# Paged attention: rotary keys on 32 partitions and one product per group; add and maximum in one instruction

## The chip, the cores and the metric

One core of a Trainium2 chip runs one program for a whole decoder layer. The metric is the device time of that program in microseconds. Three runs of the kernel before gave 2715.28, 2719.64 and 2720.17 us; the median is 2719.64.

## The reference

The layer has two mixers (retention and multi-head latent attention) over a prompt of 2048 positions and over 8 decode sequences of 8 new tokens. The change is in the latent attention of the decode sequences, which reads a paged cache of 4096 positions (32 pages of 128) per sequence:

```python
s_past = (jnp.einsum('bthc,bkc->bhtk', q_lat, past_lat)      # c = 256 latent values
          + jnp.einsum('bthr,bkr->bhtk', q_pe, past_pe))     # r = 32 rotary values
s_new  = ...                                                 # the same against the 8 new keys, causal mask
p = jax.nn.softmax(jnp.concatenate([s_past, s_new], axis=-1) * scale, axis=-1)
o_lat = einsum('bhtk,bkc->bthc', p[..., :P], past_lat) + einsum('bhtk,bkc->bthc', p[..., P:], c_kv)
```

Eight heads and eight tokens make 64 query rows per sequence. All is float32; the kernel splits each operand of a product into a high half (rounded to fp32r) and a low half (the remainder) and adds the products of the halves.

## The kernel before

The program runs stage by stage: the projections and retention (`front`), the decode attention (`decode`), the prompt's attention (`attend`) and the output (`merge`). `decode` calls `latent_queries` (L1131), which builds the query operand `qall`, and `attend_paged` (L1201), which the change is about. The engines run five separate instruction lists, written out by hand, and meet at semaphores.

`attend_paged` works on groups of G = 4 pages, 512 keys. A sequence is 8 groups and a ninth, short one with its 8 new keys; there are 72 groups in all, numbered t. In its turn t each engine does, in the order of its list:

- TensorE: `turn(t+1)` transposes a group's keys into PSUM, banks 0 and 1 for the two latent halves (L1487, four transposes each) and bank 2 for the rotary values of all four pages at once (L1490, 128 columns = 4 pages x 32 values). There is one set of these banks. Half c of a group may be turned when VectorE has read that half of the group before (semaphore `ltl`). Then `turn_probs` (L1526) for the group ten turns back, `scores(t)` (L1510 for the latent halves, L1514 for the rotary part), and `values` (L1539) for the group eleven turns back.
- ScalarE: `keys_high(t+1)` copies the key banks to fp32r, first latent half, rotary part (L1327), second latent half (L1328); then the high half of the probabilities (L1346), the exponentials (L1337), and `low_rows(t)` (L1354), a copy of the lower 64 rows of the scores.
- VectorE: `keys_low(t+1)` subtracts to get the low halves, first latent half, rotary part (L1385), second latent half (L1386); it waits for ScalarE's second latent copy before the last two. Then the high half of the values (L1395), the low half of the probabilities (L1406), and `whole(t)`: it adds the upper 64 rows and the low rows of the scores (L1416) and takes the maximum of the sum (L1423).
- GpSimd: the low half of the values (L1309).

The stationary operand of a score product, `qb`, has 128 columns: 64 queries' high halves and 64 low halves, so one product yields both row blocks. For the rotary part `qb` has four blocks (index 2 to 5), of which block 2 + k is zero outside partitions 32k to 32k + 31: this picks page k out of the transposed tile, whose partitions hold four pages. Hence eight products per group, for four pages and two halves of the keys, each with 128 rows and 128 columns.

Of the kernel before, what the change touches and what calls it, by code (L numbers as in the profile page):

```python
# [8 lines left out]
F32 = mybir.dt.float32  # L9
F32R = mybir.dt.float32r  # L10
# [6 lines left out]
P = 128  # L17
# [1113 lines left out]
def latent_queries(nc, T, qall):  # L1131


    with ExitStack() as ctx:
# [20 lines left out]

        @block.gpsimd
        def _(g):
            g.memset(qall[:, 2:6].bitcast(F32), 0.0).then_inc(nil, 1)

        @block.scalar  # L1160
        def _(a):
# [6 lines left out]
        @block.vector  # L1168
        def _(v):
            v.wait_ge(loaded, 64)  # L1170
            v.wait_ge(nil, 1)
            for j in range(4):
                for x in range(2):
                    v.tensor_copy(by_seq(qall[32 * j:32 * j + 32, 2 + j, :, 64 * x:64 * x + 64]),
                                  qs[x][NOPE:QD].bitcast(F32).rearrange("p h (b t) -> p h b t", b=DEC_B)).then_inc(q_pe, 1)
            v.wait_ge(hi, 1)
            v.tensor_tensor(ukt_lo[:].rearrange("p h c -> p (h c)"), bk[0:NOPE, 0:4].rearrange("p k n -> p (k n)"),
                            ukt_hi[:].rearrange("p h c -> p (h c)").bitcast(F32), ALU.subtract).then_inc(lo, 1)
            for c in range(2):
                v.wait_ge(q_hi, c + 1)  # L1180
                v.tensor_tensor(by_seq(qall[:, c, :, 64:128]), bk[:, 4 + c].rearrange("p (h b t) -> p h b t", h=NH, b=DEC_B),
                                by_seq(qall[:, c, :, 0:64].bitcast(F32)), ALU.subtract).then_inc(q_lo, 1)
# [18 lines left out]
def attend_paged(nc, T, qall, ol):  # L1201
# [4 lines left out]
    with ExitStack() as ctx:  # L1206
# [2 lines left out]
        hide = sb("p_hide", [NS, DEC_T])  # L1209
        lat, pe = sb("p_lat", [P, 2, N_PAGES, KL]), sb("p_pe", [P, 2, N_PAGES, ROPE])  # L1210
        lat_n, pe_n = sb("p_lat_n", [DEC_T, 2, KL]), sb("p_pe_n", [DEC_T, 2, ROPE])
        qb = [sb(f"p_qb{u}", [P, 6, P], F32R) for u in range(2)]
        lt = [[sb(f"p_lt{x}{u}", [P, 2, W], F32R) for x in range(2)] for u in range(2)]
        rt = [[sb(f"p_rt{x}{u}", [P, PAGE], F32R) for x in range(2)] for u in range(2)]
        low_q = sb("p_low_q", [NS, 2, W])
        sc = sb("p_sc", [NS, 2, PAST + DEC_T])
        mx, m1, nm = sb("p_mx", [NS, 2, NG + 1]), sb("p_m1", [NS, 1]), sb("p_nm", [NS, 2])
# [10 lines left out]

        groups = "qk low sa mxs ex tp pth ptl nh nl pv".split()
        seqs = "qc red nm den rcp dg of oc rs fin".split()

        halves = "tq lth ltl".split()
        S = {x: sem("p_" + x) for x in groups + seqs + halves}
# [80 lines left out]
        def _(a):  # L1316
            a.wait_ge(consts, 32)

            def keys_high(b, u, j):
                w, n = keys(j)  # L1320
                s = parity(u, j)
                rr, rw = (P, PAGE) if j < NG else (ROPE, DEC_T)
                grp(a, "qk", b, j - 2)
                for c in range(2):
                    half(a, "tq", b, j, c)
                    if c:
                        a.activation(rt[s][0][0:rr, 0:rw], bk[0:rr, 2, 0:rw], ACT.Copy)  # L1327
                    a.activation(lt[s][0][:, c, 0:w], bk[:, c, 0:w], ACT.Copy).then_inc(S["lth"], 1)  # L1328

            def exps(b, u, j):  # L1330
# [42 lines left out]
        def _(v):  # L1373
# [4 lines left out]
            def keys_low(b, u, j):  # L1378
                w, n = keys(j)
                s = parity(u, j)  # L1380
                rr, rw = (P, PAGE) if j < NG else (ROPE, DEC_T)
                for c in range(2):
                    half(v, "lth", b, j, c)
                    if c:
                        v.tensor_tensor(rt[s][1][0:rr, 0:rw], bk[0:rr, 2, 0:rw], rt[s][0][0:rr, 0:rw].bitcast(F32), ALU.subtract)  # L1385
                    v.tensor_tensor(lt[s][1][:, c, 0:w], bk[:, c, 0:w], lt[s][0][:, c, 0:w].bitcast(F32), ALU.subtract).then_inc(S["ltl"], 1)  # L1386

            def values_high(b, u, j):
# [20 lines left out]
            def whole(b, u, j):  # L1409
                w, n = keys(j)  # L1410
                s = parity(u, j)
                grp(v, "low", b, j)
                grp(v, "ex", b - 2, j)
                dst = sc[:, u, j * W:j * W + w]
                if j < NG:
                    v.tensor_tensor(dst, bk[0:NS, 3 + s, 0:w], low_q[:, s, 0:w], ALU.add).then_inc(S["sa"], 1)  # L1416
                else:
                    v.tensor_tensor(dst, bk[0:NS, 3 + s, 0:w], low_q[:, s, 0:w], ALU.add).then_inc(masked, 1)
                    v.wait_ge(masked, b + 1)
                    v.tensor_tensor(dst, dst, hide[:], ALU.add).then_inc(S["sa"], 1)  # L1420
                grp(v, "sa", b, j)
                seq(v, "red", b - 2)
                v.tensor_reduce(mx[:, u, j:j + 1], dst, AX.X, ALU.max).then_inc(S["mxs"], 1)  # L1423
                if j == NG:
                    grp(v, "mxs", b, NG)
                    seq(v, "nm", b - 1)
                    v.tensor_reduce(m1[:], mx[:, u], AX.X, ALU.max).then_inc(S["red"], 1)
                    seq(v, "red", b)
                    grp(v, "ex", b - 2, NG)
                    v.tensor_scalar(nm[:, u:u + 1], m1[:], -SCALE, None, ALU.mult).then_inc(S["nm"], 1)  # L1430
# [43 lines left out]
        def _(p):  # L1474
# [3 lines left out]
            def turn(b, u, j):  # L1478
# [3 lines left out]
                if j < NG:  # L1482
                    for c in range(2):
                        if c:
                            half(p, "ltl", b, j - 1, 1)
                        for k in range(G):
                            i = p.transpose(bk[:, c, k * PAGE:(k + 1) * PAGE], lat[:, u, j * G + k, c * P:(c + 1) * P], ident[:])  # L1487
                        if not c:
                            i.then_inc(S["tq"], 1)
                    i = p.transpose(bk[:, 2, 0:PAGE], pe[:, u, j * G:(j + 1) * G].rearrange("p k r -> p (k r)"), ident[:])  # L1490
                else:
                    half(p, "ltl", b, j - 1, 1)
                    p.sem_inc(passed, 1)
                    for c in range(2):
                        i = p.transpose(bk[:, c, 0:DEC_T], lat_n[:, u, c * P:(c + 1) * P], ident[0:DEC_T, 0:DEC_T])
                        if not c:
                            i.then_inc(S["tq"], 1)
                    i = p.transpose(bk[0:ROPE, 2, 0:DEC_T], pe_n[:, u], ident[0:DEC_T, 0:DEC_T])
                i.then_inc(S["tq"], 1)

            def scores(b, u, j):
# [6 lines left out]
                for c in range(2):  # L1508
                    for x in range(2):
                        p.matmul(out[:, 0:w], qb[u][:, c], lt[s][x][:, c, 0:w], start=(c + x == 0), stop=False)  # L1510
                for k in range(n):
                    rows, rw = (P, PAGE) if j < NG else (ROPE, DEC_T)
                    for x in range(2):
                        i = p.matmul(out[:, k * PAGE:k * PAGE + rw], qb[u][0:rows, 2 + k], rt[s][x][0:rows, 0:rw],  # L1514
                                     start=False, stop=(k == n - 1 and x == 1))
                i.then_inc(S["qk"], 1)

            def turn_probs(b, u, j):
                w, n = keys(j)
# [102 lines left out]
def decode(nc, T):  # L1622
    with ExitStack() as ctx:
        sb, _, _ = kit(nc, ctx)
        ol = sb("ol", [P, 2, NH, NS])
        with ExitStack() as inner:
            qall = inner.enter_context(nc.sbuf_tensor("qall", [P, 6, DEC_B, P], F32R))
            latent_queries(nc, T, qall)
            attend_paged(nc, T, qall, ol)
        latent_values(nc, T, ol)  # L1630
# [628 lines left out]
```

## Time and profile before

| | |
|---|---|
| median of three runs | 2719.64 us |
| the profiled execution | 2721.65 us |
| its span | 2719.9 us |
| TensorE busy, share of span | 2543.8 us, 94% |
| VectorE busy | 1462.3 us, 54% |
| ScalarE busy | 1082.5 us, 40% |
| GpSimd busy | 580.2 us, 21% |
| mean granted clock of TensorE | 0.963 |
| paged attention | about 1372 to 1697 us |

PE is TensorE's matmul, PEld its weight load, DVE is VectorE, ACT ScalarE, POOL GpSimd. The time of a matmul in the profile is partly modelled and matmuls overlap, so the spacing of their starts says more than their durations. L12 is line 12 of the kernel. A tile named p_... belongs to the paged attention, a_, m_ and d_ to the stage before it, q_ and qall to the building of the queries.

### The profile page before, as it was taken

The numbers are of one execution on the slowest core, as the hardware profiler recorded it, in microseconds if no ns is written. First come the engines' busy times: TensorE is split into PE (matmuls) and PEld (weight loads), VectorE is DVE, ScalarE is ACT, GpSimd is POOL, SyncE is SP. The second block draws the span as 40 slices with busy tenths as digits, with TensorE's granted clock in tenths as the row PEclk, the third lists the DMA queues.
The fourth block names the chain that finished last, engine by engine and source line by source line (L and its number), as shares of the span: only waits on it lengthen the run. The fifth ranks groups of instructions, "written<-read, shape, count | busy, mean of one in ns | idle before, by whom it ended". The sixth has DMA issues, their size and how long they took to land. (4 is left out here: it accounts for less than half of the span.)

```text
span 2719.9 us, 44356 instructions
## 1 busy us (share of the span) xinstructions
PE 2543.8 (94%) x15981; PEld 2257.6 (83%) x15981; DVE 1462.3 (54%) x2772; ACT 1082.5 (40%) x2351; POOL 580.2 (21%) x446
## 2 busy tenths in 40 slices
PE   6999999999999999999789998499999997899998
PEld 6999987788878887788678887488888886799987
DVE  3345543355434554355368887288888885323232
ACT  3234331234313433233256664177777774211111
POOL 0023212124002320124115555130000000232322
PEclk9999999999999999999889998599999998899999
DMA  6677765778667876567344340632333202443431
GB/s 178 190 192 219 207 203 166 201 213 228 207 197 199 225 214 184 155 179 205 106 176 131 124 132 1 162 80 70 79 69 82 69 15 87 155 155 125 158 120 56
DMA packets 470443, 402.20 MB, mean 148 GB/s; under 512 B 50577, under 2 KB 419346, under 8 KB 463058
## 3 DMA queue, kind: packets, MB, share of 16 engines
q1 hardware_dynamic: 466690, 386.51, 50.2%
q10 hardware_dynamic: 2384, 8.65, 0.9%
q0 software_dynamic: 1152, 4.19, 0.5%
q8 instruction: 129, 2.11, 0.3%
q14 instruction: 88, 0.72, 0.1%
HBM read 297.82 MB, written 139.18 MB: 161 GB/s over the span
## 5 line engine op out<-in xcount | busy, mean ns | idle before, releaser
L66 PE MATMUL a_bank<-a_h_hi,a_w_hi 128*128 128x512 f32 (+3 forms) x1680 | 608.8, 362 | 20.8 <-DVE a_w_lo L755 15.8
L68 PE MATMUL a_bank<-a_h_hi,a_w_lo 128*128 128x512 f32 (+3 forms) x1680 | 596.4, 355 | 0.0
L67 PE MATMUL a_bank<-a_h_lo,a_w_hi 128*128 128x512 f32 (+3 forms) x1680 | 596.3, 355 | 0.0
L66 PEld LDWEIGHTS a_bank<-a_h_hi,a_w_hi 128*128 128x128 f32 (+1 forms) x1680 | 315.9, 188 | 67.8 <-DVE a_w_lo L755 19.0
L68 PEld LDWEIGHTS a_bank<-a_h_hi,a_w_lo 128*128 128x128 f32 (+1 forms) x1680 | 315.4, 188 | 44.3
L572 ACT ACTIVATE a_w_hi<-a_w_raw 128x1024 fp32r<-128x1024 f32 x168 | 175.0, 1043 | 436.7 <-PE a_bank L68 278.1
L67 PEld LDWEIGHTS a_bank<-a_h_lo,a_w_hi 128*128 128x128 f32 (+1 forms) x1680 | 316.1, 188 | 38.8
L755 DVE TENSOR_TENSOR a_w_lo<-a_w_raw,a_w_hi 128x1024 fp32r<-128x1024 f32 x168 | 205.7, 1225 | 207.5 <-ACT a_w_hi L572 207.5
L1802 DVE TENSOR_TENSOR t_pt<-t_bank,t_pt 128x512 fp32r<-128x512 f32 (+3 forms) x320 | 195.0, 610 | 73.0 <-ACT t_pt L1754 70.5
L1754 ACT ACTIVATE t_pt<-t_bank 128x512 fp32r<-128x512 f32 (+3 forms) x320 | 171.2, 536 | 134.8 <-PE t_bank L1889 134.2
L1767 ACT ACTIVATE t_prob<-t_bank,t_nm 128x512 f32<-128x512 f32 (+3 forms) x320 | 197.1, 628 | 37.3 <-DVE t_nm L1819 36.3
L1812 DVE TENSOR_REDUCE t_mx<-t_bank 128x1 f32<-128x512 f32 (+3 forms) x320 | 192.2, 604 | 36.4 <-PE t_bank L1881 28.7
L1900 PE MATMUL t_bank<-t_pt,t_vt 128*128 128x256 f32 x1088 | 190.1, 299 | 7.5 <-DVE t_pt L1802 6.3
L1309 POOL TENSOR_TENSOR p_nat<-p_lat,p_nat 128x1024 fp32r<-128x1024 f32 x64 | 152.2, 2378 | 152.9 <-DVE p_nat L1395 152.9
L1889 PE MATMUL t_bank<-t_ident,t_prob 128*128 128x128 f32 x1088 | 172.5, 274 | 0.2 <-DVE t_pt L1802 0.2
L768 DVE COPY a_zo<-a_bank 128x512 f32<-128x512 f32 (+2 forms) x90 | 53.7, 597 | 216.9 <-PE a_bank L68 216.9
L1900 PEld LDWEIGHTS t_bank<-t_pt,t_vt 128*128 128x128 f32 x1088 | 146.1, 189 | 28.0 <-DVE t_pt L1802 22.6
L66 PE MATMUL t_bank<-t_kt,t_qt 96*128 96x512 f32 (+3 forms) x320 | 133.1, 416 | 32.1 <-DMA t_vt<-between_VS 30.6
L1889 PEld LDWEIGHTS t_bank<-t_ident,t_prob 128*128 128x128 f32 x1088 | 129.5, 141 | 17.6 <-issue 0.7
L493 POOL TENSOR_TENSOR m_zs<-m_zs,m_sin 128x1024 f32<-128x1024 f32 (+1 forms) x17 | 39.5, 2325 | 409.0 <-DMA m_cs<-in_cs_pe 409.0
L67 PE MATMUL t_bank<-t_kt,t_qt 96*128 96x512 f32 (+3 forms) x320 | 118.2, 369 | 0.0
L68 PE MATMUL t_bank<-t_kt,t_qt 96*128 96x512 f32 (+3 forms) x320 | 118.1, 369 | 0.0
(322 smaller groups left out, 5327.2 us busy)
## 6 DMA issues: line engine op xcount, KB each, us to landing
a_w_raw<-in_w_in SPq DMA_DIRECT2D x164, 512.0 KB, 4.4
between_zT<-a_zo SPq DMA_DIRECT2D x164, 256.0 KB, 3.7
between_LAT<-in_lat_pool SPq DMA_DIRECT2D x256, 128.0 KB, 2.5
p_lat<-between_LAT SPq DMA_DIRECT2D x64, 512.0 KB, 3.1
y_mg<-between_zT SPq DMA_DIRECT2D x112, 128.0 KB, 2.5
t_qt<-between_QT SPq DMA_DIRECT2D x16, 768.0 KB, 12.6
a_x<-in_x_prompt SPq DMA_DIRECT2D x16, 512.0 KB, 5.6
m_zt<-between_zT SPq DMA_DIRECT2D x16, 512.0 KB, 4.5
```

Of the source, the lines that this page charges most:

```text
L66: pe.matmul(out, lh, rh, start=start, stop=False)
L67: pe.matmul(out, lh, rl, start=False, stop=False)
L68: return pe.matmul(out, ll, rh, start=False, stop=stop)
L572: a.activation(w_hi[:, i % 2, :, 0:m], w_raw[:, i % 2, :, 0:m], ACT.Copy).then_inc(w_his, 1)
L755: v.tensor_tensor(w_lo[:, i % 2, :, 0:m], w_raw[:, i % 2, :, 0:m], w_hi[:, i % 2, :, 0:m].bitcast(F32), ALU.subtract).then_inc(w_los, 1)
L1309: g.tensor_tensor(nat[t % 3][1][0:rows, 0:n], src, nat[t % 3][0][0:rows, 0:n].bitcast(F32), ALU.subtract).then_inc(S["nl"], 1)
L1754: a.activation(pt[:, c % 4, 0:n, 0], bk[:, 5 + c % 2, 0:n * P].rearrange("p (m q) -> p m q", q=P), ACT.Copy).then_inc(S["hi"], 1)
L1767: a.activation(prob[:, s, j, 0:n], bk[:, j, 0:n], ACT.Exp, bias=nm[:, s, e:e + 1], scale=SCALE, accum_out=total[:, s, j:j + 1]).then_inc(S ...
L1802: v.tensor_tensor(pt[:, c % 4, 0:n, 1], bk[:, 5 + c % 2, 0:n * P].rearrange("p (m q) -> p m q", q=P), pt[:, c % 4, 0:n, 0].bitcast(F32), A ...
L1812: v.tensor_reduce(mx[:, s, j:j + 1], bk[:, j, 0:n * P], AX.X, ALU.max).then_inc(S["mxs"], 1)
L1889: i = p.transpose(bk[:, 5 + c % 2, m * P:(m + 1) * P], prob[:, g % 2, j, m * P:(m + 1) * P], ident[:])
L1900: i = p.matmul(bk[:, 7, 2 * P * e:2 * P * (e + 1)], vt[u][:, k0 + m], pt[:, c % 4, m].rearrange("p x q -> p (x q)"), start=(k0 + m == 0), ...
```

## The change

The rotary keys of a group are transposed page by page, each of four transposes giving 32 partitions x 128 keys in bank 2. ScalarE copies the 32 x 512 result to partitions 0 to 31 of a tile `rt`, VectorE writes the remainder to partitions 32 to 63 of the same tile. The queries' rotary block stands twice in `qb[:, 2]`, on partitions 0 to 31 and 32 to 63, so that one product with 64 rows and 512 columns gives both halves. Blocks 3 to 5 of `qb` and `qall` go. In `whole`, a full group's addition and maximum become one `tensor_tensor_reduce`; the short group keeps its separate instructions.

```diff
-            g.memset(qall[:, 2:6].bitcast(F32), 0.0).then_inc(nil, 1)
+            g.memset(qall[:, 2].bitcast(F32), 0.0).then_inc(nil, 1)
...
-            for j in range(4):
+            for j in range(2):
                 for x in range(2):
-                    v.tensor_copy(by_seq(qall[32 * j:32 * j + 32, 2 + j, :, 64 * x:64 * x + 64]),
+                    v.tensor_copy(by_seq(qall[32 * j:32 * j + 32, 2, :, 64 * x:64 * x + 64]),
...
-        qb = [sb(f"p_qb{u}", [P, 6, P], F32R) for u in range(2)]
+        qb = [sb(f"p_qb{u}", [P, 3, P], F32R) for u in range(2)]
-        rt = [[sb(f"p_rt{x}{u}", [P, PAGE], F32R) for x in range(2)] for u in range(2)]
+        rt = [sb(f"p_rt{u}", [2 * ROPE, W], F32R) for u in range(2)]
...
-                        a.activation(rt[s][0][0:rr, 0:rw], bk[0:rr, 2, 0:rw], ACT.Copy)
+                        a.activation(rt[s][0:ROPE, 0:w], bk[0:ROPE, 2, 0:w], ACT.Copy)
...
-                        v.tensor_tensor(rt[s][1][0:rr, 0:rw], bk[0:rr, 2, 0:rw], rt[s][0][0:rr, 0:rw].bitcast(F32), ALU.subtract)
+                        v.tensor_tensor(rt[s][ROPE:2 * ROPE, 0:w], bk[0:ROPE, 2, 0:w], rt[s][0:ROPE, 0:w].bitcast(F32), ALU.subtract)
...
-                    v.tensor_tensor(dst, bk[0:NS, 3 + s, 0:w], low_q[:, s, 0:w], ALU.add).then_inc(S["sa"], 1)
+                    seq(v, "red", b - 2)
+                    v.tensor_tensor_reduce(dst, bk[0:NS, 3 + s, 0:w], low_q[:, s, 0:w], 1.0, -3e38, ALU.add, ALU.max,
+                                           mx[:, u, j:j + 1]).then_inc(S["sa"], 1)
...
-                grp(v, "sa", b, j)
-                seq(v, "red", b - 2)
-                v.tensor_reduce(mx[:, u, j:j + 1], dst, AX.X, ALU.max).then_inc(S["mxs"], 1)
                 if j == NG:
-                    grp(v, "mxs", b, NG)
+                    grp(v, "sa", b, j)
+                    seq(v, "red", b - 2)
+                    v.tensor_reduce(mx[:, u, j:j + 1], dst, AX.X, ALU.max).then_inc(S["mxs"], 1)
+                    seq(v, "mxs", b)
...
-                    i = p.transpose(bk[:, 2, 0:PAGE], pe[:, u, j * G:(j + 1) * G].rearrange("p k r -> p (k r)"), ident[:])
+                    for k in range(G):
+                        i = p.transpose(bk[0:ROPE, 2, k * PAGE:(k + 1) * PAGE], pe[:, u, j * G + k], ident[:])
...
-                for k in range(n):
-                    rows, rw = (P, PAGE) if j < NG else (ROPE, DEC_T)
-                    for x in range(2):
-                        i = p.matmul(out[:, k * PAGE:k * PAGE + rw], qb[u][0:rows, 2 + k], rt[s][x][0:rows, 0:rw],
-                                     start=False, stop=(k == n - 1 and x == 1))
-                i.then_inc(S["qk"], 1)
+                p.matmul(out[:, 0:w], qb[u][0:2 * ROPE, 2], rt[s][:, 0:w], start=False, stop=True).then_inc(S["qk"], 1)
```

## Rows read from the trace of the kernel before

**Rows 1.** The page, part 1: busy time, share and count of each engine.
```profile
PE 2543.8 (94%) x15981; PEld 2257.6 (83%) x15981; DVE 1462.3 (54%) x2772; ACT 1082.5 (40%) x2351; POOL 580.2 (21%) x446
```

**Rows 2.** Busy time by stretch: start:end, length, engines, granted clock, DMA share, GB/s.
```profile
1410.00:1650.00 240.00, 239.49 (x1792) 214.25 (x1790) 213.60 (x459) 152.57 (x411) 126.74 (x58) 1.00 0.37 120
...
1380.00:1396.00 16.00, 15.72 (x115) 13.97 (x114) 13.57 (x25) 9.93 (x21) 0.00 (x0) 1.00 0.97 363
```

**Rows 3.** Waits from 1415 to 1650 us: total, times, longest.
```profile
DVE p_sc L1416 <- ACT p_low_q L1354: 16.9, 42, 0.9
PEld p_bank L1526 <- issue: 8.4, 50, 0.2
```

**Rows 4.** Timeline of TensorE, one step: start us, us, line, form, count.
```profile
1500.84 1.04 PE L1487 MATMUL p_bank<-p_ident,p_lat 128*128 128x128 f32 x8
1501.71 0.27 PE L1490 MATMUL p_bank<-p_ident,p_pe 128*128 128x128 f32 x1
1501.91 0.46 PE L1526 MATMUL p_bank<-p_ident,p_prob 64*128 64x64 f32 x4
1502.30 1.19 PE L1510 MATMUL p_bank<-p_lt,p_qb 128*128 128x512 f32 x4
1503.33 1.00 PE L1514 MATMUL p_bank<-p_rt,p_qb 128*128 128x128 f32 x8
1504.17 1.17 PE L1539 MATMUL p_bank<-p_nat,p_pt 128*128 128x256 f32 x8
1505.18 0.27 PE L1487 MATMUL p_bank<-p_ident,p_lat 128*128 128x128 f32 x1
```

**Rows 5.** Timeline, earlier stage: transposes with 96 and 32 columns.
```profile
194.03 1.03 PE L1055 MATMUL a_bank<-a_ident,m_qs 128*96 128x128 f32 x8
...
551.94 0.27 PE L1046 MATMUL a_bank<-a_ident,m_ke 128*32 128x128 f32 x1
```

**Rows 6.** Timeline, earlier stage: products around a change of rows.
```profile
494.36 0.39 PE L67 MATMUL a_bank<-a_h_lo,a_w_hi 128*128 128x512 f32 x1
494.58 0.39 PE L68 MATMUL a_bank<-a_h_hi,a_w_lo 128*128 128x512 f32 x1
494.90 0.48 PE L1091 MATMUL a_bank<-m_am,d_ones 64*128 64x256 f32 x1
...
413.58 0.50 PE L66 MATMUL a_bank<-m_vs,m_kt_hi 64*128 64x512 f32 x1
413.92 0.51 PE L67 MATMUL a_bank<-m_vs,m_kt_hi 64*128 64x512 f32 x1
```

**Rows 7.** Timeline of VectorE in the step of rows 4, with idle time before.
```profile
1500.66 0.68 DVE L1416 TENSOR_TENSOR p_sc<-p_bank,p_low_q 64x512 f32<-64x512 f32 x1 [0.36 <-ACT p_low_q L1354]
...
1502.17 0.69 DVE L1386 TENSOR_TENSOR p_lt<-p_bank,p_lt 128x512 fp32r<-128x512 f32 x1
...
1502.82 0.29 DVE L1385 TENSOR_TENSOR p_rt<-p_bank,p_rt 128x128 fp32r<-128x128 f32 x1
```

**Rows 8.** Timeline at the start of the stage, before any values are due.
```profile
1380.48 1.07 PE L1487 MATMUL p_bank<-p_ident,p_lat 128*128 128x128 f32 x8
...
1384.15 0.42 PEld L1487 LDWEIGHTS p_bank<-p_ident,p_lat 128*128 128x128 f32 x4 [0.38 <-DVE p_lt L1386]
...
1384.96 0.28 ACT L1327 ACTIVATE p_rt<-p_bank 128x128 fp32r<-128x128 f32 x1 [0.25 <-PE p_bank L1490]
...
1399.22 0.26 PE L1495 MATMUL p_bank<-p_ident,p_lat_n 8*128 8x8 f32 x2 [0.45 <-DVE p_lt L1386]
...
1404.65 1.45 PE L1487 MATMUL p_bank<-p_ident,p_lat 128*128 128x128 f32 x8 [1.52 <-DVE p_lt L1386]
```

**Rows 9.** Timeline of VectorE: copies to 32 partitions, in pairs.
```profile
1345.17 0.75 DVE L1174 CAST qall<-q_qs 32x512 fp32r<-32x512 f32 x2 [19.14 <-DMA q_qs<-between_QS]
...
1345.95 0.42 DVE L1174 CAST qall<-q_qs 32x512 fp32r<-32x512 f32 x1
1345.95 0.75 DVE L1174 CAST qall<-q_qs 32x512 fp32r<-32x512 f32 x2
```

More of the change, by code:

```diff
@@ L1224, in attend_paged @@
         bk = ps("p_bank", [P, 8, 512])
-        groups = "qk low sa mxs ex tp pth ptl nh nl pv".split()
-        seqs = "qc red nm den rcp dg of oc rs fin".split()
+        groups = "qk low sa ex tp pth ptl nh nl pv".split()
+        seqs = "qc mxs red nm den rcp dg of oc rs fin".split()
         halves = "tq lth ltl".split()
@@ L1321, in keys_high @@
                 s = parity(u, j)
-                rr, rw = (P, PAGE) if j < NG else (ROPE, DEC_T)
                 grp(a, "qk", b, j - 2)
@@ L1380, in keys_low @@
                 s = parity(u, j)
-                rr, rw = (P, PAGE) if j < NG else (ROPE, DEC_T)
                 for c in range(2):
@@ L1626, in decode @@
         with ExitStack() as inner:
-            qall = inner.enter_context(nc.sbuf_tensor("qall", [P, 6, DEC_B, P], F32R))
+            qall = inner.enter_context(nc.sbuf_tensor("qall", [P, 3, DEC_B, P], F32R))
             latent_queries(nc, T, qall)
```

## The prediction

> **What bounds the kernel now.** The page first: TensorE is busy 94% of the span, VectorE 54%, ScalarE 40% [rows 1]. That is a mean over stages, and the edits lie in one of them, paged attention, from about 1372 to 1697 us. The stretches of that stage come next [rows 2]: from 1410 to 1650 us TensorE is busy 239.5 of 240 us at a granted clock of 1.00 (2.4 GHz), VectorE 213.6, ScalarE 152.6. A busy TensorE can still be one that waits, so the waits of the same stretch decide [rows 3]: VectorE waits 16.9 us in all for ScalarE's copy of the low rows, and TensorE's only entry is 8.4 us of "issue" at L1526, 0.17 us each, which waits for nobody. One step of it [rows 4] then shows what TensorE spends 4.345 us on (1500.84 to 1505.18, one group of four pages): 8 latent transposes and 1 rotary transpose 0.109 us apart, 4 transposes of probabilities, 4 score products of 512 columns, 8 rotary products of 128 columns (1503.33 to 1504.17, 0.84 us, 0.105 each), 8 value products (1.01 us). No gap is left. So the stage runs at TensorE's order of issue, and an edit pays through the starts of its matmuls; what VectorE saves is worth nothing while it has its wait of 0.36 us a step [rows 7].
>
> **TensorE, the rotary transposes.** One transpose of 128 columns becomes four of 32 columns. No row shows four of those in a row. Bounds: eight transposes with 96 columns take 1.03 us, as eight with 128 columns do in 1.04 us [rows 4, 5], so the number of columns did not matter between 96 and 128, and the one transpose with 32 columns has the same 0.27 us as the others [rows 5]: upper end 0.109 each. Lower end: the spacing of the probability transposes, which move 64 columns, 0.08 (the four end after 0.46 us, the last of them lasts 0.22, three spacings lie before it [rows 4]). The new ones still move 128 columns of the identity, as those of rows 5, so I take 0.109: three more are +0.33 us a step (low end +0.21).
>
> **TensorE, the rotary products.** Eight products with 128 rows become one with 64 rows and 512 columns. The obvious count, 8 x 0.105 against 0.23 for one of 512 columns, says -0.6 us. But the rows show a price for changing the number of rows. Nine transposes at 0.109 from 1500.84 end at 1501.82, and L1526, which has 64 rows, starts at 1501.91: 0.09 late [rows 4]. Back again: the last of its four starts at 1502.15, 0.08 behind the one before, and the 128-row product starts at 1502.30, 0.07 more than that. In the earlier stage a 512-column product is followed 0.22 later by one with 128 rows and 0.32 later by one with 64 [rows 6]. The first 64-row product then takes 0.34 to its successor instead of 0.23, since its weights could not be loaded ahead [rows 6]. So: last L1510 to rotary product 0.32, the product with its exposed load 0.34, the change back 0.09, and at the first value product, which then loads late too, something between 0 and the 0.11 that it costs there; I take 0.05. Together 0.80. Today the same stretch is 0.236 + 0.84 = 1.08. Saved: 0.28 us (0.43 if both loads stay hidden, 0.20 if the value product loses its whole load and the change back costs 0.02 more).
> Net for a full step: +0.33 - 0.28 = +0.05 us. Of about 55 full steps after the start that is +2.8. In 7 of them the scores stand ahead of the small value products of 8 rows, where the change is paid today already: 0.14 less each, -1.0. In the 8 short steps one small product of two goes, one spacing of 0.1 each by those above: -0.8. Sum of the steady part +1.0 us; its ends are +0.21 - 0.43 = -0.22 and +0.33 - 0.20 = +0.13 a step, -14 and +8 us over 64.
>
> **VectorE.** The remainder of the rotary keys goes from 128x128 (0.29 us) to 32x512. Instructions on 64 partitions with 512 elements take 0.68 [rows 7], as those on 128 do, so I take 0.68: +0.39; the low end is 0.29, should only the total count. Its output now starts at partition 32. Two copies to the same partitions start 0.33 apart (0.75 for both, 0.42 for one); the next pair, on other partitions, starts 0.78 after, so that this spacing is 0.45 [rows 9]: 0.1 more at each change, +0.2. Adding (0.68) and reducing (0.68, 1.51 us from the add's start to the next subtraction [rows 7]) become one instruction. None like it is in the trace: at least 0.68, one pass; at most 1.51, both passes with the present gap. I take 0.68 to 0.9, one pass and the writing out of the maximum, since both of today's passes run at the same rate. VectorE's own work is then 0.65 + 0.69 + 0.69 + 0.60 + 0.42 + 0.8 = 3.85 us of 4.40, less than today's 3.99 (4.35 less 0.36). It hides behind TensorE; without that cover the saving would be 0.1 us a step.
> A rule of the Trainium skill speaks against this edit: Vector Engine (DVE) Microarchitecture Reference, "7. Points that are easy to get wrong", has the family of instructions with an accumulator at half throughput when both sources come from SBUF and are not bf16. Here one source is in PSUM; by the rule as it stands nothing is lost, and were it to hold here too, rival C is the result.
>
> **ScalarE.** Its rotary copy goes from 0.28 to that of 32x512, 0.6 as for 64x512: +0.33 of 4.40, with 1.5 us idle [rows 2]. Hidden in the steady part, but it lies in a chain of its own, next.
>
> **The chain through the key bank.** The bank of transposed keys exists once. The second half of a group may be transposed only when VectorE has read the one before; ScalarE then copies the rotary part, then the second latent half, and VectorE waits for that last copy before both of its subtractions. At the start of the stage this chain is visible: TensorE waits for VectorE at 1384.15 (0.38 us), 1399.22 and 1404.65, and ScalarE for the rotary transpose at 1384.96 [rows 8]. From 1380.48 to 1399.22 six steps take 3.12 each, with TensorE nearly full [rows 2] and now and then late. Afterwards the chain is: wait seen 0.06, eight transposes to the last start 0.82 (0.055 of it the load after the wait), its duration 0.27, to ScalarE 0.03, rotary copy 0.48 to the next start, latent copy 0.60, to VectorE 0.03, 0.69 to the next start and 0.68: 3.66 us. That is under 4.40, so it does nothing in the steady part, and above 3.12. Six steps from the second group on: the short step starts at 1380.48 + 0.44 + 6 x 3.66 = 1402.9 instead of 1399.22, +3.6. The short step gains 0.3, the product's saving. Of the next two full steps the first holds the wait of 1.52 us [rows 8]; both take 3.3 now and go to about 3.6 or 3.7: +0.8. Sum +4.1 us. In the 7 later sequences the full step beside the short one, the shortest of all, comes near this chain: I put 0.1 each, an estimate, +0.7.
> Bounds: 0.3 (nothing but TensorE's +0.05) and, with a whole load and the instruction at 1.5 us in the way, 6.
>
> **At nothing.** The query prologue copies 4 blocks instead of 8 (1.55 us less) while TensorE transposes weights beside it and ScalarE waits for those; the fill on GpSimd shrinks ahead of the arrival of the queries. The copy of queries for each sequence is half as long, on VectorE, which has room. The waits on the maxima disappear from a queue that is not late. No DMA is added or moved. The end of the stage runs at GpSimd's subtractions, untouched.
>
> **Sum.** +1.0 + 4.1 + 0.7 = +5.8 us. The profiled execution took 2721.65 us for a span of 2719.9; 2.0 more than the median shown. 2721.65 + 5.8 = 2727.45, in terms of the median 2719.64 + 5.8 = 2725.4.
>
> **Rivals.**
> A, the above: TensorE breaks even, the start pays. 2725.4, own range 2721 to 2730.
> B, the 32-column transposes come cheaper, or the single product hides its load. For: no row shows four of 32 columns in a row, nor one 64-row product by itself. Against: 96 columns at the 0.109 of 128. With 0.07 each a step is 0.16 shorter than in A: 64 x 0.16 = 10 us less, 2715; half of that gives 2720.
> The Trainium skill says so: TensorE: Matmul & The Clock Gate, "LDWEIGHTS (loading the stationary operand)", makes a load's time go with its columns. By it 32 columns save three quarters of each load; the trace has no gain from 128 to 96.
> C, the fused instruction needs two passes, 1.45 us. VectorE's work becomes 4.50 us a step and with some 0.05 for the hand-overs it sets the step instead of TensorE's 4.40: +0.15 x 55 = 8 on top of A, 2734. It decides from 1.35 us on. For: no row of it; against: TensorE's work still leaves 0.5 us.
> D, the start is not slowed, since data or TensorE fill it: 2721.5. For: TensorE was busy 15.7 of 16 us there [rows 2]. Against: the waits of rows 8.
> That the edit does not do what it says I leave out: every removed matmul is plain in the diff.
>
> **Chances.** A 0.45, B 0.25, C 0.10, D 0.20. Less than 0.2% (5.4 us) is no difference that a measurement of this kernel can tell. A is above it in most of its range (0.38) and below in 0.07; B is half faster, half the same; C slower; D the same. Faster 0.12, same 0.40, slower 0.48. The predicted time is A's, 2725.4; the range reaches into B and C: 2716 to 2733.
>
> **What would show it.** The steady turn-to-turn time 4.40 instead of 4.345, with 12 transposes 0.109 apart, 0.32 ahead of the rotary product and 0.43 behind. At the start 3.66 from turn to turn, with TensorE's wait for VectorE grown to 0.7. One fused instruction of 0.7 to 0.9 us and a VectorE that waits about 0.5 us a step. It is wrong if the four small transposes take under 0.3 us, if the rotary product is followed within 0.3, if TensorE shows waits for VectorE between 1420 and 1650, or if the start keeps its 3.12.

## The result and the profile after

The changed kernel takes 2730.97 us (median of five runs, 2730.16 to 2733.76), the kernel before, run beside it, 2715.30 (five runs, 2715.18 to 2720.17). The ratio is 1.0053, 95% interval 1.0039 to 1.0068: slower by 0.53%, about 14 us, where +5.8 us was forecast (the two medians are 15.7 apart). The profiled execution took 2730.17 us for a span of 2728.4.

The page and the stretches of the stage after, beside [rows 1, 2]; the columns are those of [rows 1, 2]. First the page's part 1:

```profile
PE 2543.3 (93%) x15717; PEld 2217.1 (81%) x15717; DVE 1462.1 (54%) x2768; ACT 1109.3 (41%) x2351; POOL 578.0 (21%) x446
```

Then busy time by stretch:

```profile
1380.00:1396.00 16.00, 13.46 (x79) 9.31 (x77) 11.08 (x23) 9.60 (x18) 0.00 (x0) 1.00 0.57 214
1410.00:1650.00 240.00, 234.47 (x1526) 178.50 (x1525) 208.50 (x443) 167.81 (x397) 121.98 (x57) 1.00 0.37 119
```

TensorE was busy 239.49 of 240 us before; now it idles 5.5, at the same clock. At the start of the stage it idles 2.5 of 16 us, against 0.3. The waits from 1415 to 1650 us (total, times, longest) name some of it:

```profile
DVE p_rt L1383 <- ACT p_lt L1327: 18.1, 34, 0.6
PEld p_bank L1512 <- issue: 17.5, 48, 0.4
PEld p_bank L1487 <- DVE p_lt L1384: 4.9, 6, 0.8
PE p_bank L1487 <- DVE p_lt L1384: 3.5, 6, 0.6
```

The last two lines have no counterpart in [rows 3]: six times in this stretch, once a sequence, TensorE waits for VectorE.

Where the time went, from the two profiled executions. A turn is the start of a group's first latent transpose. The stage is taken from its first turn to the first product of the values' tail.

| us | before | after | difference |
|---|---|---|---|
| whole stage | 326.14 | 340.03 | +13.9 |
| start, to the third sequence's first turn | 65.30 | 71.20 | +5.9 |
| each of the five sequences in the middle | 37.65 | 39.00 | +1.35 (x5 = 6.75) |
| last sequence, to its short group | 34.14 | 35.50 | +1.36 |
| tail | 38.48 | 38.34 | -0.1 |
| after the stage | 1021.2 | 1022.3 | +1.1 |

(The stage began 6.5 us earlier in the profiled execution after, at 1366.07 against 1372.53. The first copy of the queries, which waits for a DMA, began at 1338.65 against 1345.17, also 6.5 earlier, so the DMA moved the stage and not the shorter copies; spans of the two profiles are not subtracted.)

The nine turn-to-turn times of a sequence in the middle, in order:

| | 1 | 2 | 3 | 4 | 5 | 6 | 7 | 8 | 9 |
|---|---|---|---|---|---|---|---|---|---|
| before | 3.37 | 4.11 | 3.86 | 5.35 | 4.35 | 4.34 | 4.35 | 4.43 | 3.51 |
| after | 3.58 | 4.24 | 3.78 | 6.18 | 4.40 | 4.40 | 4.40 | 4.49 | 3.51 |

The undisturbed steps 5 to 8 grew by the 0.05 us forecast. The fourth grew by 0.83 us in each of the last six sequences, 5.0 us, and no term of the sum stood for it beyond the 0.05 of every step. (The expectations below call it the sixth step; it is this fourth interval.)

TensorE's timeline of one undisturbed step after, beside [rows 4]:

```profile
1502.87 1.03 PE L1487 MATMUL p_bank<-p_ident,p_lat 128*128 128x128 f32 x8
1503.74 0.60 PE L1491 MATMUL p_bank<-p_ident,p_pe 128*32 128x128 f32 x4
1504.27 0.46 PE L1522 MATMUL p_bank<-p_ident,p_prob 64*128 64x64 f32 x4
1504.65 1.20 PE L1511 MATMUL p_bank<-p_lt,p_qb 128*128 128x512 f32 x4
1505.78 0.50 PE L1512 MATMUL p_bank<-p_rt,p_qb 64*128 64x512 f32 x1
1506.21 1.21 PE L1535 MATMUL p_bank<-p_nat,p_pt 128*128 128x256 f32 x8
1507.27 0.93 PE L1487 MATMUL p_bank<-p_ident,p_lat 128*128 128x128 f32 x7
```

Turn to turn 1502.87 to 1507.27, 4.40. The four small transposes (L1491) last 0.60 in all with 0.27 each, so they start 0.11 apart. The rotary product (L1512) starts at 1505.78, and the value products at 1506.21, 0.43 later.

Groups of instructions from 1415 to 1650 us, shapes apart (count | busy, mean ns of one | idle before):

```profile
L1415 DVE CUSTOM_DVE_ANT_0 p_sc<-p_bank,p_low_q 64x512 f32<-64x512 f32 x49 | 32.9, 672 | 0.0
L1383 DVE TENSOR_TENSOR p_rt<-p_bank,p_rt 32x512 fp32r<-32x512 f32 x48 | 32.7, 680 | 19.3 <-ACT p_lt L1327 18.1
L1491 PEld LDWEIGHTS p_bank<-p_ident,p_pe 128*32 128x32 f32 x192 | 18.6, 97 | 1.7
L1512 PEld LDWEIGHTS p_bank<-p_rt,p_qb 64*128 64x128 f32 x54 | 9.9, 183 | 17.6 <-issue 17.5
L1441 DVE TENSOR_SCALAR p_dg<-p_ident,p_rinv 64x64 f32<-64x64 f32 x6 | 8.9, 1479 | 0.2
L1415 DVE DVE_READ_ACCUMULATOR2_ANT p_mx<- 64x1 f32 x48 | 3.6, 74 | 0.0
```

The fused instruction is one pass, 0.672 us, and 0.074 for reading its maximum out: rival C, which had it at two passes, has fallen. The row to stop at is L1441, `inverse`'s multiplication of a 64x64 identity: 1.48 us for 64 columns. The timeline around it, all engines, leads to the fourth interval:

```profile
1445.61 2.38 POOL L1309 TENSOR_TENSOR p_nat<-p_lat,p_nat 128x1024 fp32r<-128x1024 f32 x1 [3.37 <-DVE p_nat L1393]
...
1446.36 0.15 DVE L1438 RECIPROCAL p_rinv<-p_den 64x1 f32<-64x1 f32 x1
...
1446.55 1.48 DVE L1441 TENSOR_SCALAR p_dg<-p_ident,p_rinv 64x64 f32<-64x64 f32 x1
...
1447.96 0.67 DVE L1384 TENSOR_TENSOR p_lt<-p_bank,p_lt 128x512 fp32r<-128x512 f32 x1
...
1448.66 0.68 DVE L1383 TENSOR_TENSOR p_rt<-p_bank,p_rt 32x512 fp32r<-32x512 f32 x1
...
1449.36 0.69 DVE L1384 TENSOR_TENSOR p_lt<-p_bank,p_lt 128x512 fp32r<-128x512 f32 x1
...
1450.10 0.33 PE L1487 MATMUL p_bank<-p_ident,p_lat 128*128 128x128 f32 x1 [0.57 <-DVE p_lt L1384]
```

And the same place in the kernel before:

```profile
1444.75 2.38 POOL L1309 TENSOR_TENSOR p_nat<-p_lat,p_nat 128x1024 fp32r<-128x1024 f32 x1 [2.83 <-DVE p_nat L1395]
...
1446.81 0.37 DVE L1441 TENSOR_SCALAR p_dg<-p_ident,p_rinv 64x64 f32<-64x64 f32 x1
1447.11 0.67 DVE L1386 TENSOR_TENSOR p_lt<-p_bank,p_lt 128x512 fp32r<-128x512 f32 x1
...
1447.90 0.67 DVE L1386 TENSOR_TENSOR p_lt<-p_bank,p_lt 128x512 fp32r<-128x512 f32 x1
...
1452.56 0.60 PE L1548 MATMUL p_bank<-p_fold,p_oc 128*128 128x64 f32 x4
1453.09 0.43 PE L1550 MATMUL p_bank<-p_dg,p_ones 64*128 64x64 f32 x2
```

In both, p_dg ends within 0.05 us of the end of GpSimd's subtraction (1447.99 after, 1447.13 before). Before, it began 0.32 us ahead of that end and lasted 0.37; after, 1.44 us ahead and 1.48. Two parts make up the 1.12 us between them, as two runs below show: the fused instruction brings VectorE to p_dg 0.70 earlier (1.02 us ahead of GpSimd's end with that edit alone), and the rotary edit lets GpSimd begin 0.42 later (0.74 ahead with that alone), since it is released by VectorE's own cast L1393. So the 0.7 us that the fused instruction saves are spent standing still, and then the rotary subtraction, now 0.68 instead of 0.27, puts VectorE late for the key bank. Before, its last subtraction of the group ended at 1448.57 and TensorE began to write that bank again at 1449.65, 1.1 us later; after, TensorE was due at about 1449.37 and had to wait until 1450.10. The interval was a us longer than its neighbours before as well, but not by a wait: it holds the six products of the finished sequence's result (L1548, L1550; 1452.56 to 1453.45), and TensorE is never idle in it.

### The profile page after: what moved, and what is told of

Read it like the earlier page. It is cut to its first block and busy times, and to the rows that moved or that the text cites. A ratio compares the mean times of both kernels' runs of the same rounds, so it can differ in the third digit from the quotient of the medians.

```text
span 2728.4 us, 43775 instructions
## 1 busy us (share of the span) xinstructions
PE 2543.3 (93%) x15717; PEld 2217.1 (81%) x15717; DVE 1462.1 (54%) x2768; ACT 1109.3 (41%) x2351; POOL 578.0 (21%) x446
```

## The experiments

Theory: three costs add up: the 64-row product on TensorE (+0.05 a step), the longer chain through the key bank at the start, and `inverse` on VectorE in the fourth interval. Rivals: the fused instruction is what costs; or the border steps grow from TensorE's order alone. Medians are set against the kernel before on the same chip (2715.75 us beside the first four runs, 2719.32 beside the next four, 2718.57 beside the last two). "Per sequence" is one of the five in the middle, from the profiled execution.

| run | ratio to before, 95% | stage | start | per sequence | fourth interval |
|---|---|---|---|---|---|
| before | | 326.14 | 65.30 | 37.65 | 5.35 |
| after | 1.0053 (1.0039 to 1.0068) | 340.03 | 71.20 | 39.00 | 6.18 |
| e1_rotary_only | 1.0065 (1.0051 to 1.0079) | 343.90 | 74.03 | 39.00 | 6.19 |
| e2_fused_only | 0.9981 (0.9972 to 0.9991) | 321.51 | 61.90 | 37.65 | 5.35 |
| e3_inverse_early | 1.0056 (1.0041 to 1.0071) | 340.17 | 73.46 | 38.50 | 5.71 |
| e4_128_rows | 1.0009 (0.9996 to 1.0021) | 329.37 | 71.09 | 37.02 | 6.00 |
| e12_dg_on_scalar | 1.0044 (1.0026 to 1.0062) | 336.31 | 71.82 | 38.19 | 5.41 |
| e8_rotary_middle | 1.0006 (0.9995 to 1.0016) | 325.95 | 62.16 | 38.05 | 5.59 |
| e9_128_rows_middle | 0.9945 (0.9930 to 0.9960) | 309.56 | 58.32 | 35.85 | 5.95 |
| e11_all_act | 0.9915 (0.9899 to 0.9932) | 301.57 | 58.01 | 34.81 | 5.03 |
| e13_old_rotary_best | 0.9979 (0.9969 to 0.9989) | 322.32 | 61.92 | 37.65 | 5.35 |
| e16_64_rows_best | 0.9991 (0.9982 to 1.0001) | 322.41 | 61.52 | 37.85 | 5.39 |

**The rotary edit alone.** The changed kernel with addition and reduction separate again.

```diff
-                    v.tensor_tensor_reduce(dst, bk[0:NS, 3 + s, 0:w], low_q[:, s, 0:w], 1.0, -3e38, ALU.add, ALU.max,
-                                           mx[:, u, j:j + 1]).then_inc(S["sa"], 1)
+                    v.tensor_tensor(dst, bk[0:NS, 3 + s, 0:w], low_q[:, s, 0:w], ALU.add).then_inc(S["sa"], 1)
+                    grp(v, "sa", b, j)
+                    v.tensor_reduce(mx[:, u, j:j + 1], dst, AX.X, ALU.max)
```

> The rotary change alone; addition and maximum stay two instructions. Theory 1 (TensorE's order of issue sets the step; the third part of the loss comes from the small scaling p_dg on VectorE, which in the changed kernel stands still until GpSimd's subtraction ends, 1.48 us instead of 0.37, because the fused instruction brings it 0.7 us earlier): full steps stay at 4.40 us, p_dg lasts 0.6 to 0.9 us, the sixth step of a sequence falls from 6.2 to about 5.4, the start keeps its 3.67; 5 to 6 us faster than the changed kernel, about 2725. Rival (the fused instruction is what pays, its removal loads VectorE): slower than the changed kernel, VectorE then waits for nobody and steps grow over 4.45.

Measured: 2736.30 us. Every interval within a middle sequence is that of the changed kernel to 0.01 us, the fourth too (6.19). So the rotary edit carries the whole steady loss. The reduction's 0.7 us is made up by p_dg, which now begins 0.74 us ahead of GpSimd's end and lasts 0.78 instead of 1.48. The shorter p_dg was expected; that the interval would fall to 5.4 with it was not borne out, since p_dg ends with GpSimd's subtraction whenever it begins. The start is 2.8 us longer than after; part of that is a lower clock, below.

**The fused instruction alone**, on the kernel before (the `tensor_tensor_reduce` of the diff and nothing of the rotary keys).

> The kernel before with the fused addition and maximum alone. Theory 1: full steps stay at 4.345 us, since TensorE sets them; p_dg is brought forward under GpSimd's subtraction and lasts over 1 us, but VectorE has 1 us of slack there, so no more than 1 us in all either way: the time of before. Rival (VectorE's saving is worth something): steps under 4.34, 2 to 5 us faster. Other rival (the fused instruction by itself costs the 0.85 us a sequence): 6 us slower.

Measured: 2711.18 us, faster by 0.19%. Within a sequence nothing moves; the stage gains 4.6 us, 3.4 of them at the start, where a step takes 2.77 us against 2.88 and 3.17 by turns: [rows 8] show that start waiting for VectorE. "At nothing" was right for the steady part and wrong there. The rival that the fused instruction costs has fallen.

**The inverse one step later in the order**, between the key bank's subtractions and the values' cast (`t - LAG - 1` instead of `t - LAG`), where GpSimd is not running.

```diff
+                b = ended(t - LAG - 1)
+                if b is not None:
+                    inverse(b, b % 2)
...
-                b = ended(t - LAG)
-                if b is not None:
-                    inverse(b, b % 2)
```

> The changed kernel with the three small instructions of inverse() (sum, reciprocal, p_dg) moved in VectorE's list, one step later and ahead of the copy that starts GpSimd's subtraction, so that GpSimd is idle when p_dg runs. Theory 1: p_dg 0.25 us, the sixth step 5.4 instead of 6.2, 7 x 0.8 = 5 to 6 us faster than the changed kernel. Rival (the sixth step is long for another cause, the result's products or the chain through the key bank): p_dg short, the step still 6.2, no gain.

Measured: 2731.82 us, no gain within the interval where 5 to 6 us were expected; per sequence 0.50 us shorter. The timeline shows the multiplication at its own length, and who is late in its place:

```profile
1452.84 0.25 DVE L1441 TENSOR_SCALAR p_dg<-p_ident,p_rinv 64x64 f32<-64x64 f32 x1
1453.01 0.68 DVE L1393 CAST p_nat<-p_lat 128x1024 fp32r<-128x1024 f32 x1
...
1453.61 0.41 DVE L1404 TENSOR_TENSOR p_pt<-p_bank,p_pt 128x256 fp32r<-128x256 f32 x1
1453.77 2.38 POOL L1309 TENSOR_TENSOR p_nat<-p_lat,p_nat 128x1024 fp32r<-128x1024 f32 x1 [2.31 <-DVE p_nat L1393]
...
1454.12 0.43 PE L1522 MATMUL p_bank<-p_ident,p_prob 64*128 64x64 f32 x4 [0.25 <-issue]
```

0.25 us without GpSimd beside it, 1.48 with it: the stall is shown. But the subtraction of the probabilities' low half (L1404) now comes late, and TensorE's next transposes of probabilities (L1522) start 0.10 behind its end. The profile names no releaser there, but it is the last thing that they wait for in the kernel's order. So 0.36 of the 0.83 us stays.

**The inverse on ScalarE**, on the changed kernel.

```diff
+                b = ended(t - LAG - 1)
+                if b is not None:
+                    a.activation(dg[:], ident[0:NS, 0:NS], ACT.Copy, scale=rinv[:]).then_inc(S["dg"], 1)
...
-                v.tensor_scalar(dg[:], ident[0:NS, 0:NS], rinv[:], None, ALU.mult).then_inc(S["dg"], 1)
```

> The changed kernel with the scaling p_dg made by ScalarE, one step later in its list, and nothing else moved on VectorE. Theory 1 (VectorE is late by the whole of inverse() in the fifth step, 1.9 us of which 1.48 are p_dg; e3 moved the lateness onto the copy and the low half of the probabilities, for which TensorE then waited): the sixth step falls from 6.2 to 5.4, p_dg takes 0.2 us, full steps stay 4.40; 5 to 6 us faster than the changed kernel, about 2725. Rival (another wait stands behind it): the sixth step stays over 5.7 as in e3.

Measured: 2732.55 us against 2719.32. The group of that instruction in the same stretch:

```profile
L1372 ACT ACTIVATE p_dg<-p_ident,p_rinv 64x64 f32<-64x64 f32 x6 | 2.0, 332 | 0.0
```

The fourth interval falls to 5.41, which is 5.35 plus the 0.05 of every step, and TensorE no longer waits in it. With the fused instruction alone it stays at 5.35 although p_dg lasts 1.07: it takes both the held-up p_dg and the longer rotary work on VectorE to make the +0.83. Per sequence 0.81 us less, the stage 3.7 us less although its start took 0.6 more. The 5 to 6 us expected of the whole kernel did not show: 1.0044 against 1.0053, and the two 95% intervals overlap.

**128 rows instead of 64** in the rotary product, the rows 64 to 127 of `rt` filled with zeros once.

```diff
-        rt = [sb(f"p_rt{u}", [2 * ROPE, W], F32R) for u in range(2)]
+        rt = [sb(f"p_rt{u}", [P, W], F32R) for u in range(2)]
+            for x in range(2):
+                g.memset(rt[x][2 * ROPE:P].bitcast(F32), 0.0).then_inc(ready, 1)
-                p.matmul(out[:, 0:w], qb[u][0:2 * ROPE, 2], rt[s][:, 0:w], ...)
+                p.matmul(out[:, 0:w], qb[u][:, 2], rt[s][:, 0:w], ...)
```

> The changed kernel with the rotary tile widened to 128 partitions, of which 64 to 127 hold zeros written once, and the one rotary product made with 128 rows instead of 64: the same columns and one more half of array that multiplies zeros. Theory 1 (a change of the number of rows costs 0.09 us each way and bares the weight loads behind it): the product follows the last latent one after 0.23 instead of 0.32 us and its successor comes 0.23 instead of 0.43 later, full steps 4.40 - 0.33 = 4.07 us, 55 x 0.33 = 18 us off, less what VectorE's waits take back: 2713 to 2718. Rival (the product costs by its columns alone, the spacing is the price of the single product): steps stay 4.40 and the time too.

Measured: 2716.98 us against 2715.75, no difference to the kernel before. TensorE's timeline:

```profile
1505.46 1.20 PE L1513 MATMUL p_bank<-p_lt,p_qb 128*128 128x512 f32 x4
1506.50 0.39 PE L1514 MATMUL p_bank<-p_rt,p_qb 128*128 128x512 f32 x1
1506.72 1.10 PE L1537 MATMUL p_bank<-p_nat,p_pt 128*128 128x256 f32 x8
```

The product lasts 0.39 instead of 0.50, its successor starts 0.22 later instead of 0.43, and the full step is 4.00 us instead of 4.40. Half of the array's rows multiply zeros, and the step is 0.40 us shorter: 0.09 before the product, 0.21 behind it, and 0.10 at the first value product, whose successor starts 0.12 later instead of 0.22. So the change of rows alone costs more than the product.

**The rotary transposes between the two latent halves**, with semaphores of their own, so that ScalarE and VectorE take the rotary part while TensorE transposes the second half, on the changed kernel.

```diff
+                            grp(p, "rtl", b, j - 1)
+                            for k in range(G):
+                                i = p.transpose(bk[0:ROPE, 2, k * PAGE:(k + 1) * PAGE], pe[:, u, j * G + k], ident[:])
+                            i.then_inc(S["tr"], 1)
...
-                    half(v, "lth", b, j, c)
+                        grp(v, "rth", b, j)
                         v.tensor_tensor(rt[s][ROPE:2 * ROPE, 0:w], bk[0:ROPE, 2, 0:w], ...).then_inc(S["rtl"], 1)
+                    half(v, "lth", b, j, c)
```

> The changed kernel with the rotary part taken out of the chain through the key bank: TensorE transposes it between the two latent halves, with semaphores of its own, ScalarE and VectorE take it in the same order, and VectorE no longer waits for the second latent copy before it. The same instructions, other order and waits. Theory 1 (the start is slow by the chain of 3.67 us): the chain of the second half is then 0.06 + 0.5 + 0.27 + 0.03 + 0.6 + 0.03 + 0.68 = 2.2 us, so TensorE's own 2.95 sets the steps at the start; 7 steps x 0.7 = 4 to 6 us faster than the changed kernel; full steps stay at 4.40, the sixth step at 6.2. Rival (the start is slow by data or by the clock): steps at the start stay 3.67.

Measured: 2719.97 us against 2719.32. A step at the start takes 2.82 us instead of 3.67 and the start 62.2 instead of 71.2: the chain through the key bank was the limit of those steps. (Of the 9 us, 2.3 lie in the first two steps, where the clock also rose 3.0 us sooner, below.) The fourth interval falls to 5.59 too, since VectorE is no longer so late for the bank; a full step stays 4.40, TensorE's own. The ninth interval, around the short group, falls from 3.51 to 3.24: in the changed kernel TensorE idled 0.23 us there, between its short transposes and those of the probabilities (L1522), which started 0.10 behind the end of VectorE's L1404 (1512.20 to 1512.30).

**Both of these**, and then with the inverse on ScalarE as well.

> e4 and e8 together: the rotary product with 128 rows, 64 of them zeros, and the rotary part in the middle. Theory 1: the gains add, full steps 4.00 as in e4, steps at the start 2.6 to 2.9, so 13 + 5 us off the changed kernel, about 2711 and below the kernel before. Rival (with steps of 4.00 VectorE or the chain sets them anyway, 3.85 of work): no more than e4, 2717.

> e9 with p_dg on ScalarE as in e12. Theory 1: the sixth step loses another 0.8 us, 7 x 0.8 = 5 to 6 us below e9, about 2706, 0.35% below the kernel before. Rival (VectorE is then full in other steps too): same as e9.

Measured: 2704.20 and 2695.62 us against 2719.32, 7 and 10 us better than expected. The gains do not get in each other's way: apart the two edits shorten the stage by 10.7 and 14.1 us, together by 30.5; part of the surplus is the lower clock in the start of the 128-row run. The stage is 16.4 us shorter than with the middle order alone, and another 8.0 with the inverse on ScalarE, whose fourth interval goes from 5.95 to 5.03. TensorE's timeline of a step of the last one:

```profile
1503.24 0.60 PE L1497 MATMUL p_bank<-p_ident,p_lat 128*128 128x128 f32 x4
1503.67 0.60 PE L1493 MATMUL p_bank<-p_ident,p_pe 128*32 128x128 f32 x4
1504.11 0.60 PE L1497 MATMUL p_bank<-p_ident,p_lat 128*128 128x128 f32 x4
...
1506.06 0.40 PE L1521 MATMUL p_bank<-p_rt,p_qb 128*128 128x512 f32 x1
```

This version beats both kernels: 0.85% under the one before, and by the two ratios about 1.4% under the changed one.

**Is that gain the rotary edit's?** The same surroundings (fused instruction, middle order, inverse on ScalarE) once with the old rotary form, one transpose and eight products, and once with the new form on 64 rows.

> The kernel before with everything of e11 except the rotary change: the fused addition and maximum, the rotary part between the latent halves with semaphores of its own, p_dg on ScalarE; the rotary keys still one transpose and eight products. It prices the rotary change in its 128-row form, against e11 (2695.6). Theory 1 (TensorE's order of issue): full steps stay 4.345, start 2.8, about the fused kernel's 2711 less 1; so the rotary change with 128 rows is worth 0.35 us a step, some 15 us. Rival (what e11 gained came from the order and the waits): e13 is within 4 us of e11.

> e11 with the rotary product on 64 rows, as the change has it: the order and p_dg of e11. Theory 1: full steps 4.40 and the sixth 5.40, start 2.8; slower than e13 by the 0.05 a step and what short steps add, 2715 or so, and 55 x 0.4 = 20 us slower than e11. Rival (the 64 rows cost only in the change's own surroundings): within 6 us of e11.

Measured: 2713.40 and 2716.06 us against 2718.57. The old form has a stage of 322.32 us, the new one on 64 rows 322.41, on 128 rows 301.57. The intervals of the first two overlap (0.9979 and 0.9991); that of the third (0.9915) lies 0.0037 below the nearer. With its surroundings in order the edit on 64 rows brings nothing, on 128 rows 20.8 us of the stage.

## Why the prediction was right, and what its size missed

Right in direction and in three reasons: TensorE about even, the start slower, the fused instruction one pass. But the sum held 5.8 us of the 13.9 that the stage grew. The time, 2730.97, lies in the range and 5.5 us above the value named, and part of that closeness is luck: the forecast started from 2719.64, and the kernel before, run beside the changed one, took 2715.30. One of the four signs of being wrong that the prediction named did come: TensorE waits for VectorE between 1420 and 1650, six times. By the steps:

- **Rotary transposes**, 0.109 apart: measured 0.109. The Trainium skill, TensorE: Matmul & The Clock Gate, "LDWEIGHTS (loading the stationary operand)", has the load's time go with its columns. The loads did get shorter, 0.097 us against 0.140 for 128 columns and so by less than a third, but the spacing did not, and rival B has nothing from it. (The lower bound, read as 0.08 from a mean, would have been 0.06: the last three of the transposes of [rows 4] start 0.06 apart. The sum did not use it.)
- **Rotary product**, 0.32 ahead and 0.43 behind: measured 0.327 and 0.432, and the step 4.40. The price of the change of rows, assembled from [rows 4, 6] at 0.34 us (0.09 in, 0.11 for the bared load, 0.09 back, 0.05 at the values), is 0.40 by the 128-row run: the value products bear 0.10. The Trainium skill, TensorEngine Tiling (Array Packing), "Key Properties", says that changing the tiling mode drains TensorE. The runs agree for the rows, and give the price; the step from 128 to 32 columns, at the first of the small transposes, starts 0.109 behind its predecessor like all the others (1503.74).
- **The chain through the key bank**, 3.66 a step: measured 3.67, with TensorE's wait of 0.64 as forecast. The timeline after (1386.98 is one turn's second half, 1390.65 the next):

```profile
1386.98 0.66 PE L1487 MATMUL p_bank<-p_ident,p_lat 128*128 128x128 f32 x4 [0.64 <-DVE p_lt L1384]
1387.48 0.60 PE L1491 MATMUL p_bank<-p_ident,p_pe 128*32 128x128 f32 x4
...
1388.11 0.59 ACT L1326 ACTIVATE p_rt<-p_bank 32x512 fp32r<-32x512 f32 x1 [1.07 <-PE p_bank L1491]
1388.61 0.57 ACT L1327 ACTIVATE p_lt<-p_bank 128x512 fp32r<-128x512 f32 x1
...
1389.21 0.68 DVE L1383 TENSOR_TENSOR p_rt<-p_bank,p_rt 32x512 fp32r<-32x512 f32 x1 [1.08 <-ACT p_lt L1327]
...
1389.90 0.69 DVE L1384 TENSOR_TENSOR p_lt<-p_bank,p_lt 128x512 fp32r<-128x512 f32 x1
...
1390.65 0.33 PE L1487 MATMUL p_bank<-p_ident,p_lat 128*128 128x128 f32 x1 [0.64 <-DVE p_lt L1384]
```

  Each link is the one listed. The eight steps up to the short group were to grow by 3.6 us and grew by 5.4: four of them take 3.67, but the second of the stage took 6.33 against 5.11, both under the lower clock, and the one before the short group 5.16 against 3.78. The short step gained the 0.3 forecast; the next two, forecast to grow by 0.8 together, took 6.48 against 6.51. Up to the third sequence the start grew by 5.9, where +4.1 and some 0.35 of the other terms were forecast: 1.4 missed.
- **VectorE "has room", the edits "at nothing"**: this is the step that failed, and more than half of the error. The slack was read from a mean, 3.85 us of work in 4.40. In one step of each sequence VectorE also has the sum, the reciprocal and p_dg, and there it had no room: +0.83 us instead of +0.05 in six sequences, 4.7 us missed. The 5.35 of that interval before was no sign of it, since TensorE was busy throughout. Two others were in the trace before. One is the margin: in that interval 1.1 us lay between VectorE's last subtraction and TensorE's next use of the bank, and the edit adds 0.39 us of rotary subtraction a step by the prediction's own count. The other is that p_dg, 0.25 us in one sequence, took 0.37 in six and 2.06 in another, each of these ending 0.05 us behind a subtraction of GpSimd. The casts of the stage's tail show the same, 2.74 us for what takes 0.68 with GpSimd idle:

```profile
1679.28 2.37 POOL L1309 TENSOR_TENSOR p_nat<-p_lat,p_nat 128x1024 fp32r<-128x1024 f32 x1 [0.63 <-DVE p_nat L1395]
...
1679.45 2.74 DVE L1395 CAST p_nat<-p_lat 128x1024 fp32r<-128x1024 f32 x1
```

- **The steps beside the short group**: in the order of the table the terms give +0.23 for the first interval (three more transposes, one small product less), +0.05, -0.09 (0.05 less the 0.14 of the small value products) and, for the ninth, which has no rotary transposes of a full group, -0.28; for the chain +0.1 was put on top. Measured: +0.21, +0.13, -0.08 and 0.00. So the ninth interval is the one that failed, and the second in part. With the rotary part in the middle they are 3.24 and 4.16, which is 0.27 and 0.08 less and what the terms alone give: the changed kernel loses this 0.35 to waiting, 0.23 of it seen as TensorE's idle time in the ninth interval, where 0.1 had been put. Less the 0.78 missed in its fourth interval a sequence grew by 0.57 us (1.35 - 0.78), where the forecast has 0.21 ((1.0 + 0.7) / 8): 2.2 us over six sequences.
- **The fused instruction's gain**, forecast 0: 3.4 us at the start when alone. In the changed kernel the chain through the bank covers it.

Together: 4.7 missed in the fourth interval, 1.4 at the start and 2.2 at the borders, on +5.8, make +14.1; the stage grew by 13.9.

## What to carry to other kernels

When an edit moves work onto an engine with slack, take the slack in every kind of step, not from the mean of a stretch: set the end of that engine's last result against the start of what waits for it, and look for the instructions that only some steps have. Look in the trace before for an instruction whose duration varies at the same shape: something holds it up. Keep the number of rows of TensorE's products constant through a loop; a step with the product padded with zeros to 128 rows was 0.40 us shorter than with the same one on 64. And a saving on an engine can be eaten by its next instruction, if that one waits for something which does not come earlier.

## What the runs showed of the hardware

- VectorE's fp32 multiplication from SBUF to SBUF (p_dg, 64x64) does not proceed while GpSimd subtracts from SBUF: begun 0.32, 0.74, 1.02 and 1.44 us ahead of GpSimd's end it lasted 0.37, 0.78, 1.07 and 1.48; alone 0.25. The casts of the tail were held up in the same way (2.74 against 0.68). The reduction of the kernel before, with its one source in SBUF, took its usual 0.68 beside GpSimd (1445.84, inside 1444.75 to 1447.13). The fused instruction and the subtractions, which read one operand from PSUM, ran beside GpSimd at their full rate; VectorE and GpSimd in the undisturbed step after:

```profile
1503.14 2.37 POOL L1309 TENSOR_TENSOR p_nat<-p_lat,p_nat 128x1024 fp32r<-128x1024 f32 x1 [2.03 <-DVE p_nat L1393]
1503.31 0.67 DVE L1415 CUSTOM_DVE_ANT_0 p_sc<-p_bank,p_low_q 64x512 f32<-64x512 f32 x1
...
1504.19 0.69 DVE L1384 TENSOR_TENSOR p_lt<-p_bank,p_lt 128x512 fp32r<-128x512 f32 x1 [0.20 <-ACT p_lt L1327]
```

  The Trainium skill, SBUF — State Buffer, "Who interferes with whom", has a port pair shared by the two engines. In VectorE's two-port modes, which copies, casts and `tensor_scalar` can enter, the engine that issues first holds it for the whole instruction and the other blocks; with at most one SBUF source outside those modes there is no contention. The trace agrees in all the cases above.
- Time went with the elements of a partition: 32x512 took 0.68 us on VectorE and 0.59 on ScalarE, as 128x512 does, though it holds as many elements as 128x128 (0.29).
- TensorE's granted clock is at 1.2 GHz when the stage begins, in every profile, and rises to 2.4 GHz 7.5 us after the first turn in the kernel before, 8.3 in the changed one, and 4.0 to 5.3 in the runs with the middle order and the new rotary form. So the starts of the table differ by this too: in the run with the inverse on ScalarE it rose after 4.3 us, and the first two steps took 7.75 us against 9.11 in the changed kernel.
- The clock fell again in some starts: in the runs of the rotary edit alone, the early inverse, the 128 rows and the inverse on ScalarE it was at 1.2 GHz for part of the time between 1398 and 1412 us, after steps in which TensorE waited for the key bank each time. For the 128 rows, by stretch:

```profile
1398.00:1412.00 14.00, 12.12 (x62) 9.71 (x63) 8.47 (x24) 8.07 (x18) 1.68 (x1) 0.76 0.00 0
```

  The changed kernel, with the same waits, has 1.00 there, as have all those with the middle order. In the first three of these runs the second step after the short group took 5.42, 6.05 and 5.90 us against 3.93 in the changed kernel: that 1.5 to 2.1 us lies in the starts of the table, and is part of why the 128 rows show no gain there (71.09). Why the changed kernel was spared stays open.
